# The opening of a decoder layer as eight steps of one 128-column chunk, with the modulation summed along rows

## The diff under test

The opening becomes eight steps, (q, d) for q in 0 to 3 and d in 0, 1, each of one 128-column chunk of x. The host now lays out x transposed by chunks, the early part of w_ada transposed by chunks (so that a chunk's 128 outputs lie on the partitions and the 1024 inputs along the row), wg and wu by blocks, and the small bias and norm rows as columns. TensorE's transposes, its sums by ones and the transpose of the norm rows go. In their place two matmuls by a row of ones spread c over the partitions, ScalarE takes silu of it, and for each step VectorE makes two passes of 128x1024 that multiply and sum along the row (shift, then scale). ScalarE then scales and shifts the chunk in place in SBUF, and all the rounding of quarters is ScalarE's. Each step feeds 24 matmuls (both blocks), except that step 0 and 1 are done first for block 0 and then for block 1. The s1, s2 and s4 sums move from VectorE to GpSimd, with s3, the low parts of block 1, and the weight sums of block 2 between them. Weights of w_ada for step n+1 are transferred before x of step n; block 1 has its own place in the temporaries, and block 2 is loaded at the end of the stream.

```diff
+EARLY_STEPS = tuple((q, d) for q in range(KC) for d in range(2))
+EARLY_RING = 4
+class ByChunks:
+    steps = EARLY_STEPS
+    pieces = tuple((f, what, n) for n in range(len(EARLY_STEPS)) for f in range(2) for what in PLACE)
+    homes = ("a11", "s4", "s3", "a12", "a22", "s1", "s2")
+    def __init__(self):
+        open_0 = [(0, what, n) for n in (0, 1) for what in PLACE]
+        open_1 = [(1, what, n) for n in (0, 1) for what in PLACE]
+        self.opening = open_0 + open_1 + list(self.pieces[4 * len(PLACE):])
...
-    def turn(self, pe, x, uf, m):
-        at, k = divmod(m, KC)
-        t, d = divmod(self.plan.quarters[at], 2)
-        if self.plan.placed_by(m):
-            pe.wait_ge(self.placed, self.plan.placed_by(m))
-        for i in range(4):
-            last = pe.transpose(self.banks[:, self.plan.bank(m), i * P:(i + 1) * P],
-                                x[:, 4 * t + i, (d * KC + k) * P:(d * KC + k + 1) * P], self.ident[:, :])
-        last.then_inc(self.turned, 1)
-    def place(self, act, uf, m, scale, shift):
-        at, k = divmod(m, KC)
-        blk = self.plan.quarters[at]
-        c = blk % 2 * KC + k
-        act.wait_ge(self.turned, m + 1)
-        act.activation(uf[:, blk, k, :], self.banks[:, self.plan.bank(m), :], ACT.Identity, scale=scale[:, c:c + 1],
-                       bias=shift[:, c:c + 1]).then_inc(self.placed, 1)
+    def place(self, act, uf, n, t, mods):
+        u = uf[:, n, t, :]
+        act.activation(u, u, ACT.Identity, scale=mods[:, n, 1:2], bias=mods[:, n, 0:1]).then_inc(self.placed, 1)
...
-    def make_s1(self, dve, uf, k):
-        dve.wait_ge(self.placed, self.quarter_placed(3, k))
-        dve.wait_ge(self.s_made["s3"], k + 1)
-        dve.wait_ge(self.a_split["a21"], k + 1)
-        dve.tensor_tensor(uf[:, 2, k, :], uf[:, 2, k, :], uf[:, 3, k, :], ALU.add).then_inc(self.s_made["s1"], 1)
-    def make_s2(self, dve, uf, k):
-        dve.wait_ge(self.s_made["s1"], k + 1)
-        dve.wait_ge(self.a_split["a11"], k + 1)
-        dve.tensor_tensor(uf[:, 0, k, :], uf[:, 2, k, :], uf[:, 0, k, :], ALU.subtract).then_inc(self.s_made["s2"], 1)
-    def make_s4(self, eng, uf, k):
-        eng.wait_ge(self.s_made["s2"], k + 1)
-        eng.wait_ge(self.a_split["a12"], k + 1)
-        eng.tensor_tensor(uf[:, 1, k, :], uf[:, 1, k, :], uf[:, 0, k, :], ALU.subtract).then_inc(self.s_made["s4"], 1)
+        pool.wait_ge(self.placed, self.quarter_placed("a21", k))
+        pool.tensor_tensor(self.blend_place(uf, "s3", k), self.blend_place(uf, "a11", k), self.blend_place(uf, "a21", k),
+                           ALU.subtract).then_inc(self.s_made["s3"], 1)
+    def make_s1(self, pool, uf, k):
+        pool.wait_ge(self.placed, self.quarter_placed("a22", k))
+        pool.wait_ge(self.s_made["s3"], k + 1)
+        pool.wait_ge(self.a_split["a21"], k + 1)
+        pool.tensor_tensor(self.blend_place(uf, "s1", k), self.blend_place(uf, "a21", k), self.blend_place(uf, "a22", k),
+                           ALU.add).then_inc(self.s_made["s1"], 1)
...
-    def plain_product(self, pe, f, what, d):
-        t = int(what[1])
+    def plain_product(self, pe, f, what, n):
+        (q, d), t = self.plan.steps[n], int(what[1])
         w = {"g": ("b11", "b21"), "u": ("b12", "b22")}[what[0]][d]
-        bank, a, slot = 4 * f + PLACE[what], f"a{t + 1}{d + 1}", SLOT[f, w]
-        pe.wait_ge(self.split if f else self.first_split, PLAIN.index(w) + 1)
-        if d == 0 and bank in self.plan.free:
-            pe.wait_ge(self.placed, self.plan.free[bank])
-        out = self.banks[:, bank, :]
-        for c in range(KC):
-            pe.wait_ge(self.a_split[a], c + 1)
-            cols = slice(c * P, (c + 1) * P)
-            for m, (b, u) in enumerate(((self.b_hi, self.a_hi), (self.b_hi, self.a_lo), (self.b_lo, self.a_hi))):
-                last = pe.matmul(out, b[slot][:, cols], u[a][:, c, :], start=(d == 0 and c == 0 and m == 0),
-                                 stop=(d == 1 and c == KC - 1 and m == 2), skip_group_check=True)
+        a, slot = f"a{t + 1}{d + 1}", SLOT[f, w]
+        pe.wait_ge((self.first_split, self.second_split)[f], PLAIN.index(w) + 1)
+        pe.wait_ge(self.a_split[a], q + 1)
+        out, rows = self.banks[:, 4 * f + PLACE[what], :], slice(q * P, (q + 1) * P)
+        for m, (b, u) in enumerate(((self.b_hi, self.a_hi), (self.b_hi, self.a_lo), (self.b_lo, self.a_hi))):
+            last = pe.matmul(out, b[slot][:, rows], u[a][:, q, :], start=(n == 0 and m == 0),
+                             stop=(n == len(self.plan.steps) - 1 and m == 2), skip_group_check=True)
         last.then_inc(self.made, 1)
-    def open_products(self, pe, first, last):
-        for f, what, d in self.plan.opening[first:last]:
-            self.plain_product(pe, f, what, d)
+    def open_products(self, pe, f, n):
+        for what in PLACE:
+            self.plain_product(pe, f, what, n)
...
+        def weights(n):
+            if n >= EARLY_RING:
+                sp.wait_ge(w_in[n % EARLY_RING], 16 * (n // EARLY_RING))
+            sp.dma_start(early_w[n], w_early[n]).then_inc(w_in[n % EARLY_RING], 16)
+        def tokens(n):
+            if n >= EARLY_RING:
+                sp.wait_ge(x_in[n % EARLY_RING], 16 * (n // EARLY_RING))
+            sp.dma_start(uf[:, n, :, :], x_t[n]).then_inc(x_in[n % EARLY_RING], 16)
+        sp.dma_start(cols[:, :], packed_cols).then_inc(cols_in, 16)
+        weights(0)
+        ffn.load_one(sp, 0, "g")
+        tokens(0)
+        ffn.load_one(sp, 0, "u")
+        weights(1)
+        weights(2)
+        tokens(1)
+        for k in "gu":
+            ffn.load_second(sp, k)
+        for n in range(2, len(steps)):
+            if n + 1 < len(steps):
+                weights(n + 1)
+            tokens(n)
+        ffn.load_next(sp, 1)
...
-        ffn.mix_weights(pool, 2)
+        for w in PLAIN:
+            ffn.split_plain(pool, 1, w)
+        for k in range(KC - 1):
+            ffn.make_s3(pool, uf, k)
+            ffn.make_s1(pool, uf, k)
+            ffn.make_s2(pool, uf, k)
+        ffn.make_s3(pool, uf, KC - 1)
+        ffn.mix_weight(pool, 2, 0)
+        ffn.make_s1(pool, uf, KC - 1)
+        ffn.mix_weight(pool, 2, 1)
+        ffn.make_s2(pool, uf, KC - 1)
+        ffn.mix_weight(pool, 2, 2)
+        for k in range(KC):
+            ffn.make_s4(pool, uf, k)
+        ffn.mix_weight(pool, 2, 3)
...
+        act.wait_ge(c_spread, 1)
+        act.activation(silu_rows, c_banks.rearrange("p a n -> p (a n)"), ACT.Silu).then_inc(silu_ready, 1)
+        def place_tokens(n):
+            q, d = steps[n]
+            act.wait_ge(modulated, n + 1)
+            act.wait_ge(x_in[n % EARLY_RING], 16 * (n // EARLY_RING + 1))
+            for t in range(2):
+                ffn.place(act, uf, n, t, early_mods)
+                ffn.round_blend(act, uf, f"a{t + 1}{d + 1}", q)
+        for w in PLAIN[:2]:
+            ffn.round_plain(act, 0, w)
+        place_tokens(0)
+        for w in PLAIN[2:]:
+            ffn.round_plain(act, 0, w)
+        place_tokens(1)
+        for n in range(2, len(steps)):
+            if n % 2:
+                for name in ("s3", "s1", "s2"):
+                    ffn.round_blend(act, uf, name, n // 2 - 1)
+            place_tokens(n)
+        ffn.round_blend(act, uf, "s3", KC - 1)
+        ffn.round_weight(act, 2, "b11")
+        ffn.round_blend(act, uf, "s1", KC - 1)
+        ffn.round_blend(act, uf, "s2", KC - 1)
+        ffn.plain_silu(act, 1, 0)
+        ffn.round_weight(act, 2, "t1")
+        ffn.plain_silu(act, 1, 1)
+        for w in WEIGHTS[4:6]:
...
+        def modulate(n, v):
+            if v == 0:
+                dve.wait_ge(w_in[n % EARLY_RING], 16 * (n // EARLY_RING + 1))
+            w = early_w[n][:, v, :]
+            dve.scalar_tensor_tensor(out=w, in0=w, scalar=1.0, in1=silu_rows, op0=ALU.mult, op1=ALU.mult,
+                                     accum_out=early_sums[:, n, v:v + 1]).then_inc(summed, 1)
+            if v:
+                dve.wait_ge(summed, EARLY * (n + 1))
+                dve.tensor_tensor(early_mods[:, n, :], early_sums[:, n, :], early_bias[:, n, :], ALU.add).then_inc(modulated, 1)
+        def split_tokens(n, t):
+            q, d = steps[n]
+            ffn.split_blend(dve, uf, f"a{t + 1}{d + 1}", q)
+        dve.wait_ge(cols_in, 16)
+        dve.tensor_scalar(early_bias[:, :, 1], early_bias[:, :, 1], 1.0, None, ALU.add).then_inc(cols_ready, 1)
+        dve.wait_ge(cols_ready, 1)
+        for v in range(EARLY):
+            modulate(0, v)
+        for w in PLAIN[:2]:
+            ffn.split_plain(dve, 0, w)
+        for t in range(2):
+            split_tokens(0, t)
+        for n in (1, 2):
+            for v in range(EARLY):
+                modulate(n, v)
+            if n == 1:
+                for t in range(2):
+                    split_tokens(n, t)
+        for n in range(2, len(steps)):
+            for t in range(2):
+                split_tokens(n, t)
+                if n + 1 < len(steps):
```

(119 more changed lines are left out.)

241 lines of the change are left out of this document (87 added, 154 removed).

## The program it belongs to

```python
mod = jax.nn.silu(c) @ w_ada[l] + b_ada[l]            # c is one row of 1024
sh1, sc1, g1, sh2, sc2, g2, sh3, sc3, g3 = jnp.split(mod[:, None, :], 9, axis=-1)
u = x * (1.0 + sc1) + sh1                             # x is 1024 x 1024, float32
x = layer_norm(ALPHA * x + 0.5 * (1.0 + g1) * swiglu(u, ffn1_wg[l], ffn1_wu[l], ffn1_wd[l]), ln_g[l, 0], ln_b[l, 0])
...
# swiglu(u, wg, wu, wd) = (silu(u @ wg) * (u @ wu)) @ wd, with wg, wu 1024 x 2816
```

## Baseline

| what | value |
|---|---|
| median of 3 runs | 1116.48 us (1115.63 to 1119.55) |
| the profiled execution: time, span of its slowest core | 1113.02 us, 1111.5 us |
| spans of the 8 cores | 1106.0 to 1111.5 us |
| busy share: TensorE, VectorE, ScalarE, GpSimd | 94%, 71%, 46%, 31% |
| TensorE, first five of 40 slices (27.8 us each), in tenths | 2 7 9 9 9 |
| a VectorE pass of 128x1024 (L1259) in the later part of this stage, beside GpSimd work | 1773 ns mean, 56 of them |
| idle of TensorE before L1376, up to 100 us, waiting for the VectorE passes of L1241 | 18.5 us |
| bytes moved in the first 100 us, this core | 17.51 MB |

### Its profile

One profiled execution on the slowest core, in us unless ns is written; L12 is line 12 of the kernel. 1 busy time (PEld: TensorE's weight loads), 2 busy tenths in 40 slices (PEclk: granted clock), 3 DMA queues, 4 the chain that ended last, 5 costly groups with the idle time before them and its releaser, 6 DMA issues. The chain is left out here.

```text
span 1111.5 us, 16943 instructions; the slowest of 8 cores (1106.0 to 1111.5 us)
## 1 busy us (share of the span) xinstructions
PE 1041.4 (94%) x4839; PEld 857.6 (77%) x4839; DVE 792.5 (71%) x1108; ACT 510.2 (46%) x878; POOL 345.0 (31%) x299
## 2 busy tenths in 40 slices
PE   2799999999999999999899999799999999979996
PEld 2578888888888888878688788699997557868785
DVE  3776778776777777567756978664735558888997
ACT  0444323232323233233464345553465455778885
POOL 0022666655556565310122010000000222524542
PEclk9989999999999999999988899899999899998888
DMA  8913465546454545477899962156432105499970
GB/s 243 283 50 114 134 190 159 183 152 190 152 183 154 177 137 183 135 207 243 234 279 253 239 173 60 29 129 197 114 99 64 40 1 181 136 313 315 322 256 32
DMA packets 134796, 187.11 MB, mean 168 GB/s; under 512 B 18521, under 2 KB 76329, under 8 KB 134704
## 3 DMA queue, kind: packets, MB, share of 16 engines
q1 hardware_dynamic: 122386, 147.77, 43.5%
q0 software_dynamic: 12320, 38.26, 13.1%
HBM read 168.34 MB, written 12.61 MB: 163 GB/s over the span
## 5 line engine op out<-in xcount | busy, mean ns | idle before, releaser
L1259 DVE SCALAR_TENSOR_TENSOR late_part_late<-ada_rows,far_silu_c,late_part_late 128x1024 f32<-128x1024 f32 x56 | 99.3, 1773 | 22.6 <-DMA ada_rows<-in_w_ada 22.6
L544 ACT ACTIVATE ffn1A_t_hi<-ffn1A_t 128x512 fp32r<-128x512 f32 x80 | 48.6, 630 | 125.7 <-POOL ffn1A_t L536 83.5
L668 PE MATMUL ffn_banks<-ffn1S_s_hi,ffn1A_t_hi 128*128 128x512 f32 x240 | 93.8, 391 | 0.0
L668 PE MATMUL ffn_banks<-ffn1S_s_hi,ffn1A_t_lo 128*128 128x512 f32 x240 | 93.4, 389 | 0.0
L668 PE MATMUL ffn_banks<-ffn1S_s_lo,ffn1A_t_hi 128*128 128x512 f32 x240 | 93.4, 389 | 0.0
L924 PE MATMUL ffn_banks<-ffn1B_d_hi 128*128 128x512 f32 x188 | 76.3, 406 | 5.1 <-DVE ffn1B_d_lo L902 3.2
L720 DVE TENSOR_TENSOR ffn1A_u<-ffn1A_u,ffn_banks 128x512 f32<-128x512 f32 x60 | 41.0, 683 | 52.6 <-PE ffn_banks L668 39.0
L924 PE MATMUL ffn_banks<-ffn1B_d_hi,ffn1B_d_lo 128*128 128x512 f32 x188 | 76.4, 406 | 0.0
L924 PE MATMUL ffn_banks<-ffn1B_d_lo,ffn1B_d_hi 128*128 128x512 f32 x188 | 76.2, 405 | 0.0
L564 DVE TENSOR_TENSOR ffn1A_t_lo<-ffn1A_t,ffn1A_t_hi 128x512 fp32r<-128x512 f32 x80 | 65.5, 849 | 5.1 <-ACT ffn1A_t_hi L544 5.1
L536 POOL TENSOR_TENSOR ffn1A_t<-ffn_raw_u,ffn_raw_g 128x512 f32<-128x512 f32 x20 | 28.0, 1399 | 128.2 <-DMA ffn_raw_u<-in_ffn_wu 118.1
(11 more groups left out here) (495 smaller groups left out, 3050.0 us busy)
## 6 DMA issues: line engine op xcount, KB each, us to landing
ada_rows<-in_w_ada POOLq DMA_DIRECT2D x56, 512.0 KB, 4.8
ffn_raw_g<-in_ffn_wg SPq DMA_DIRECT2D x22, 512.0 KB, 3.9
ffn_raw_u<-in_ffn_wu SPq DMA_DIRECT2D x22, 512.0 KB, 5.5
early_w<-in_w_ada SPq DMA_DIRECT2D x16, 512.0 KB, 9.8
over_values_slot<-in_ffn_wg SPq DMA_DIRECT2D x3, 2048.0 KB, 12.6
hidden<-ffn1A_c SPq DMA_DIRECT2D x22, 256.0 KB, 5.2
hidden<-ffn1A_u SPq DMA_DIRECT2D x22, 256.0 KB, 5.5
ffn1R_pair<-hidden POOLq DMA_DIRECT2D x22, 256.0 KB, 8.0
```

The costliest lines, as they stand in the source:

```text
L544: act.activation(self.b_hi[w][:, :], self.block_of(w), ACT.Copy).then_inc(self.rounded, 1)
L668: last = pe.matmul(out, b[w][:, cols], u[a][:, c, :], start=(not joins and c == 0 and m == 0), stop=(c == KC - 1 and m == 2), skip_group_c ...
L1259: dve.scalar_tensor_tensor(out=part_late[:, v, :], in0=ada[:, n % 2, :], scalar=silu_c[:, k:k + 1], in1=part_late[:, v, :], op0=ALU.mult, ...
```

## Timing with the edit

The kernel now needs 0.51% more time.

The changed kernel takes 1123.86 us (median of 10 runs, 1121.2 to 1130.53), the kernel before 1117.28 us (median of 10): ratio 1.0051, 95% interval 1.0031 to 1.0071. The forecast was 1094 us. The profiled execution took 1130.53 us, the longest of the ten; its cores span 1101.6 to 1129.0 us.

The account below looks back on a forecast made before the run. Stream (5.0 us a step), TensorE (5.4) and VectorE (5 to 6) nearly level, VectorE holding back the last chunks; opening 26 us shorter, 3 to 5 us returned in block 2, net about 22: 1094 us, range 1085 to 1104.

Parts of the forecast that it names:

- Its frame: Opening: counts by when block 2 starts, 94.97 us before; the 14.7 MB stream ends near 53 us, 5.0 us a step.
- The price of a step on VectorE: Opening steps: 4.6 us of VectorE work, 5 to 6 with waits and GpSimd; plain products end at 67 to 71 us.
- the forecast's own sum of the work: VectorE, each opening step: two passes at 1.28 us, two splits at 0.69, on average one s-sum split: 4.6 us.
- the addition for waits and GpSimd: VectorE, each opening step: waits and GpSimd beside it raise 4.6 us to 5 to 6.
- What is given back in blocks 2 and 3: Block 2: operands made late against TensorE's 19 us show as 3 to 5 us of gaps; afterwards everything moves forward unchanged.
- GpSimd's late operations: After the last chunk: 11 GpSimd operations of 1.28 us, 14 us; block 3's weights are loaded only after that.
- The strongest way to the other side: Opening and block 2: late GpSimd chain, VectorE passes at 1.77 us, halved clock eat the gain, delay block 3: 1120 us; slower 0.03.
- the forecast's own opening: Opening: last splits at 62 to 65 us, plain products end at 67 to 71 us, 26 us earlier than before.

## Afterwards

### Why the prediction was wrong

The forecast was 1094 us; measured were 1123.86. Its frame held: the opening counts by the moment at which block 2 begins (the third column block, the first with seven products), the transfers end before 56 us and are not what bounds it, and most of the difference is there by the end of the gate-and-up stage (ScalarE's last copy of a first product comes 5.5 us later on average, the time is 6.6 us longer). The main cause of the outcome is VectorE. Its steps in the opening took 8.0 us, not 5 to 6, so that block 2 began only 9.5 us earlier and not 26; and it carries a backlog out of the opening: its last low part for block 2 ends 13.6 us behind block 2's first matmul, 3.5 us in the kernel before. TensorE's waits on that backlog give back all of the 9.5 us, and some more. In the 60 us from block 2's first matmul on, the gap in front of it counted, TensorE stood idle for 11.3 us (mean of the cores; 0.1 before). With four edits together (the sums and low parts that had moved to GpSimd back on VectorE, VectorE's passes ahead of its splits, the first late row of w_ada, which VectorE weighs during the blocks, moved behind three mixes, block 3's weights loaded early) these 11.3 us fell to 2.1, and the kernel is 1.7% faster than the one before (0.9832, 0.9795 to 0.9869).

Point by point:

- **The price of a step on VectorE.** The forecast took 4.6 us of work and 5 to 6 us with waits, and put the end of the plain products at 67 to 71 us, a gain of 26 us. On the profiled core step 2's first split starts at 34.83 us and step 7's at 74.75, 8.0 us a step. Of these, 2.3 us are what eleven operations took longer beside GpSimd, and 1.1 us is idling behind ScalarE; the 4.6 us that are left are the forecast's own sum of the work. So the count of operations was right, and the addition for waits and GpSimd, 0.4 to 1.4 us where 3.4 were needed, is the term that was most mis-sized. The two points that follow are its two parts.
- **GpSimd beside VectorE.** Moving the sums to GpSimd was counted as relief. But the 128x512 splits took 1.77 us when one of GpSimd's sums was running and 0.69 when none was, the passes 2.30 and 1.22 us. Up to 92 us, 24 GpSimd operations lengthened 23 operations of VectorE by 23 us in all on this core, 1.0 us each, more than the 0.6 us from start to start that VectorE needs to do one itself. With the sums and the low parts of block 1 back on VectorE block 2 began at 80.9 us on average, 4.8 earlier: the plain products ended 1.1 us earlier, and the gap in front of block 2 shrank by the rest. The Trainium skill says in its page "SBUF — State Buffer", section "Who interferes with whom", that a VectorE instruction with two SBUF inputs contends with a GpSimd instruction that reads SBUF, that such contention is an exclusive lock, and that a VectorE instruction with at most one SBUF input, outside the two-port modes, does not contend; the trace agrees, down to a VectorE operation with one input in PSUM that kept its 0.68 us at 87.5 us, during 6.76 us of GpSimd sums.
- **The hand-over.** The forecast added up VectorE's operations as if they stood back to back. But VectorE modulates, ScalarE places and rounds (0.8 and 0.6 us), and VectorE then splits: in four of the eight steps it idled 1.8 to 2.1 us for this, and 14.3 us in all. The kernel before had 8.8 us of such idling in front of its splits, in the very row from which the forecast took the price of a split, and the sum left it out. With the passes for the next step put ahead of the splits the idling fell to 6.5 us and block 2 began at 78.6 us, though VectorE then waited some 4 us more for the early part of w_ada.
- **What is given back in blocks 2 and 3.** Forecast were 3 to 5 us; measured are 12.1 from block 2's start to block 4's copy. First, the low part of block 2's first weight quarter stood behind four slowed splits and was slowed itself: TensorE idled 4.31 us and then had half the clock (0.50), so that the first product took 5.25 us in place of 2.7. Second, GpSimd asks for the first late row of w_ada only after VectorE's last split of s4, VectorE's pass over it stands ahead of its mixes, and TensorE waited 5.18 us for a mix, again with half the clock behind it. Third, the weights of block 3 are asked for at 99.9 us and land at 108.5. The forecast hung them on GpSimd's late operations; those were over at 90.4 us, and the request waited for VectorE's last low part, at 99.8. The last two hide one another: from block 2's first matmul to block 3's copy it took 33.2 us, 33.8 with the row weighed later, 33.2 with block 3 loaded early, and 23.3 with all four edits (22.1 before). No run has these two edits alone.
- **The strongest way to the other side** was named: GpSimd's late chain, slowed VectorE passes and a halved clock, 1120 us. In outline that is what happened, but slower had a chance of 0.03. The slowed pass (1773 ns beside GpSimd, 1283 in the opening of the kernel before) stood among the rows of before; it should have priced every step of the opening, and did not.

What remains: the slowest core of the profiled execution lost more than the average in blocks 5 to 15 (its last copy 10.2 us behind the cores' mean), which no run explains fully; a share of some 2 us may be the new layout of the gate and up weights, by the traces only. The four edits together reached 75.3 us for block 2, not 67 to 71. They gave VectorE 20 operations more, some 12 us at 0.6 us each, so they do not test what the forecast's own opening would have reached with neither slowing nor idling.

### What to carry to other kernels

Before moving elementwise work from VectorE to GpSimd, read what VectorE's operations cost beside GpSimd's in the same profile: here each moved operation cost VectorE about 1.0 us and would have cost it 0.6. Price a streamed step by the longest loop through the engines (sum, place, round, split), not by the busiest engine's total, and put the next step's work into the gap. And when an opening is shortened, list what the steady state asks for only after the last operation of the opening and of its first block: here these requests stayed at 99 us while block 2 began 9.5 us earlier, and two of them can hide each other, so that an edit to either shows nothing.

### What the runs showed that was not expected

- GpSimd's sums slowed VectorE by a fixed amount and not by a share: 1.77 against 0.69 us for 128x512, 2.30 against 1.22 for 128x1024, the same 1.1 us for both. Which of the two was slowed went by which had started first.
- After 4.3 us without a matmul, TensorE's granted clock in the records was 0.50 (1.2 GHz) for the next stretch of 5 us, and matmuls started 0.43 us apart in place of 0.227. The product behind the gap took 2.5 us longer for it.
- Weighing the row later fully removed a 5 us wait (TensorE busy for all of 100 to 105 us) and left the time at which block 3 came unchanged, since the last product of block 2 then waited for a mix that stood behind block 3's weights.
